# One modulation column per attention unit, and an overflow block that shares the last expert's weights

## Chip, core and metric

The kernel runs on one core of a Trainium2 chip. The metric is the device time of one execution in microseconds, as the median of several runs; lower is better.

## What is computed

Two layers of a transformer-like block over 512 tokens (256 context tokens and 256 latent tokens, width 1024, all in float32). What matters here is the second half of a layer, a mixture of experts, and the modulation that each layer draws from a condition vector:

```python
sh1, sc1, g1, sh2, sc2, g2 = split(silu(c) @ w_ada + b_ada, 6)
...
g_sel = argmax(h @ w_rg + b_rg)                       # one of 4 groups
top_v, top_i = top_k(e_logits_of_group, 2)            # 2 of its 8 experts
w = softmax(top_v) * p_g
for each expert e of 32:
    hid = silu(h @ w_gate[e]) * (h @ w_up[e]) * w[e]
    y = y + hid @ w_down[e]
x = x + g2 * y
```

In layer 0 all 512 tokens go through the experts (1024 assignments to 32 experts), in layer 1 only the 256 latent tokens.

## The kernel before

The program is written out by hand for five engines, each with its own instruction stream; semaphores alone order them. SyncE issues nearly all DMAs, in program order: a load whose buffer isn't free holds up all loads behind it. TensorE (`pe`) takes its products in a fixed order.

**Layer 0's attention and the modulation columns.** After the projections, layer 0 has 48 attention units: 32 of the first mixer, then units 32 to 47 of the differential one. In each, TensorE transposes the unit's probabilities (`turn`, the matmuls of L785), makes the scores of the unit after next, multiplies the values of the unit before, and adds a slice of the merge of the three branches (8 products of 512 columns in units 32 to 39, 4 in units 40 to 47). VectorE takes the row maxima (`peak`, L2025), normalises the probabilities, copies the result and multiplies one merged tile. Between them it computes a part of the modulation: 28 columns of `silu(c) @ w_ada`, each as two multiply-and-sum instructions over a tile of 1024 values per partition (`ada_column`, L2124 and L2127), one for each of the two condition vectors. The columns begin at unit 25 (`COLUMN_FROM`), one per unit; in the units of `COLUMN_PAIRS` a second call follows. The 29th call closes the last group of four. A column's 512 KB load waits until the column two before it is done. `half_load(0)`, which waits for the last column, stands in SyncE's queue ahead of the load of `mo2`, a 2 MB weight unit for the third branch, which is multiplied after the attention.

**Layer 0's experts.** Each expert has 64 rows of room (`C`); rows over that go to overflow blocks. The loop runs over `NB[0]` = 33 blocks: places 0 to 31 hold experts 0 to 31, and block 32 is the first overflow block with the weights of whichever expert overflows first. Further overflow blocks go through a serial loop (`extra`), entered only if their count, read from `meta`, asks for it. Per block, TensorE does 16 up products (`do_up`), every second block a transpose of the next gathered rows (`gather_turn`), the down products of the block before (`do_down`) and two transposes of the hidden rows (`do_hidden`). ScalarE does the tanh and copies, VectorE the products of the hidden rows, GpSimd issues the gathers of token rows and the scatters of results. SyncE loads 3 MB per block into 6 slots for gate and up weights and 8 for down weights: place e waits for the up products of place e - 6. The last two blocks' gate and up weights come in quarters, so that the products can start earlier.

Row and weight tables (`idx`, `dest`, `wslot`) are built at the start of the stage with small matmuls (`slots`, `targets`), evacuated by VectorE. Then TensorE waits for all its PSUM tiles (`all_empty`), runs nine filling matmuls that nobody reads (`keep_busy(PS[2], 9)`), and transposes the first gathered rows. The arithmetic for the overflow block (`overflow`, parts 0 to 7) is done by VectorE in blocks 1 to 8, and its tables are built in block 12 (`OVER_AT`).

Of the kernel before, what the change touches and what calls it, by code (L numbers as in the profile page):

```python
# [20 lines left out]
NG, EG, FF = 4, 8, 256  # L21
# [43 lines left out]
for _n, _w in (("tri", 128), ("desc4", NG), ("desc32", NE), ("nth", OVER), ("place0", 64), ("place1", 64), ("block", 16),  # L65
               ("tok", 4), ("dest0", 8), ("dest1", 4), ("half", 1), ("p64", 1)):
    RCON[_n] = (_at, _at + _w)
    _at += _w
# [3 lines left out]
def build(nc, a):  # L72
# [15 lines left out]
    with ctx:  # L88
# [60 lines left out]
        slot_over = grid(arena[:, 29744:29804], OVER)  # L149
# [8 lines left out]
        rt = sb("routing", [128, 1500])[:, :]  # L158
        rat = [0]

        def rtile(n, dt=f32):
            rat[0] += n
            assert rat[0] <= 1500, rat[0]
# [16 lines left out]
        cmp15 = grid(whats[:, 0:OVER * NE], OVER)  # L180
        ov15 = rtile(16)
        meta = [rtile(16, i32) for _ in range(2)]
# [26 lines left out]
        h2_issued = sem("h2_issued")  # L209
# [20 lines left out]
        LAYER0 = {"mask_ready": 4, "rank_full": 1, "chosen_ready": 1, "gexp_in": 1, "gexp": 1, "what_ready": 1, "tables_ready": 2, "over_ready": 1, "over_tables": 1,  # L230
# [62 lines left out]
        def loads_of_slot(l, e):  # L293

            return e // NSLOT + 1 + l * len(range(e % NSLOT, NB[0], NSLOT))
# [4 lines left out]
        def downs_of_slot(l, e):  # L300

            return e // NDOWN[l] + 1 + (len(range(down_slot(1, e), NB[0], NDOWN[0])) if l and down_slot(1, e) < NDOWN[0] else 0)
# [100 lines left out]
        def _(pe):  # L403
# [197 lines left out]
            for l in range(DEPTH):  # L601
# [348 lines left out]
                if l == 1:  # L950
# [123 lines left out]
                    nx = pe.value_load(meta[l][0:1, 15:16], min_val=0, max_val=OVER)  # L1074
                    with pe.If(nx > 0):
# [39 lines left out]
                        with pe.If(nx > 1):  # L1115
                            with pe.Fori(1, OVER) as j:
# [4 lines left out]
                def slots(name, ready, n):  # L1121
# [5 lines left out]
                    for m in range(2):  # L1127
                        for t in range(TT):
                            first, final = (m, t) == (0, 0), (m, t) == (1, TT - 1)
                            if n == NE:  # L1130
                                for g in range(GS):
                                    last = mm(ps[C * g:C * g + C, 0:NE // GS], place[l][:, m, t, 0:C], what[l][:, m, t, g:n:GS], first, final)
# [19 lines left out]
                all_empty()  # L1152
# [40 lines left out]
                def do_up(e):  # L1193
                    pe.wait_ge(gu_ready[e % NSLOT], 32 * loads_of_slot(l, e))
# [6 lines left out]
                    up_products(e % 2, gu[e % NSLOT], s["gu_full"], quarter_ready[NB[l] - 1 - e] if e >= NB[l] - 2 else None, e == 0)  # L1201
# [7 lines left out]
                def do_down(e):  # L1209
                    pe.wait_ge(wd_ready[down_slot(l, e)], 16 * downs_of_slot(l, e))  # L1210
# [1894 lines left out]
```

## Time and profile before

| | us |
|---|---|
| median of 3 runs | 1482.37 (1482.2, 1482.37, 1487.47) |
| the profiled execution | 1488.79 |
| its span, first to last instruction | 1486.9 |
| TensorE busy | 1398.5 (94%) |
| VectorE busy | 779.7 (52%) |
| ScalarE busy | 366.1 (25%) |
| GpSimd busy | 177.4 (12%) |

All durations below come from the one profiled execution, which took 6.4 us longer than the median run. TensorE's clock has two levels, 1.2 and 2.4 GHz, given in the profile as a granted clock of 0.50 and 1.00; its mean was 0.982. Shares of busy time are averages over stages with different limits, so the rows further down are taken from single stretches. A matmul in float32 shows as two records in a count (18 records for nine matmuls).

### The profile page before, as it was taken

How to read it: one execution, taken by the hardware profiler on the slowest of the kernel's cores; microseconds unless marked ns; L12 is line 12 of the kernel's file. 1: busy time of each engine (PE TensorE's matmuls, PEld its weight loads, DVE VectorE, ACT ScalarE, POOL GpSimd, SP SyncE). 2: the span in 40 equal slices, each digit the busy share in tenths (PEclk: the TensorE clock that was granted, in tenths of full speed). 3: DMA queues.
4: the chain of work that ended last, by engine and by line, in shares of the span. 5: the costliest groups of instructions: out<-in, count | busy, mean ns of one | idle time of the engine just before them, and what ended most of it. 6: DMA issues, size and time to landing. Idle time of an engine off the chain costs nothing.

```text
span 1486.9 us, 19017 instructions
## 1 busy us (share of the span) xinstructions
PE 1398.5 (94%) x7438; PEld 802.7 (54%) x7438; DVE 779.7 (52%) x1710; ACT 366.1 (25%) x795; POOL 177.4 (12%) x118
## 2 busy tenths in 40 slices
PE   5999999999999999989998788999999999999886
PEld 3444445554444445565554437744678876666553
DVE  2579944568886963433211117894853444344323
ACT  4112314432223002222221224141443203000001
POOL 0021521000012120012221210152000110000000
PEclk9999999999999999999999999999999999999989
DMA  9303120144524348199999989232523479999995
GB/s 380 157 36 110 60 110 4 57 150 157 188 100 185 126 198 353 49 348 408 418 419 420 421 340 367 93 114 87 207 103 142 170 300 384 388 420 419 420 421 206
DMA packets 59980, 350.76 MB, mean 236 GB/s; under 512 B 8436, under 2 KB 15220, under 8 KB 28400
## 3 DMA queue, kind: packets, MB, share of 16 engines
q1 hardware_dynamic: 54288, 338.99, 57.5%
q0 software_dynamic: 5024, 8.40, 1.5%
q10 hardware_dynamic: 576, 2.10, 0.4%
q8 instruction: 62, 1.02, 0.3%
q14 instruction: 30, 0.25, 0.0%
HBM read 346.57 MB, written 11.80 MB: 241 GB/s over the span
## 4 chain that ended last, share of the span: by engine, by line
PE 79%; DMA 8%; DVE 5%; SPq 4%; ACT 2%; issue 1%; DVEq 0%; POOLq 0%; ACTq 0%
PE bank L439 75%; DMA arena<-w_up_in 7%; SPq L2857 2%; ACT arena L1278 2%; PE bank L785 2%; SPq L2871 1%; DVE arena L1739 1%; PE bank L539 1%; PE bank L1161 1%; DMA x<-x_in 1%; DVE arena L2127 1%; DVE am L2025 0%; DVE arena L2124 0%; PE bank L1181 0%; DMA arena<-y 0%
## 5 line engine op out<-in xcount | busy, mean ns | idle before, releaser
L439 PE MATMUL bank<-arena 128*128 128x512 f32 (+12 forms) x5944 | 1233.0, 443 | 30.5 <-DMA arena<-w_up_in 19.0
L439 PEld LDWEIGHTS bank<-arena 128*128 128x128 f32 (+4 forms) x5944 | 663.0, 162 | 512.6 <-issue 386.2
L1278 ACT ACTIVATE arena<-bank 128x512 f32<-128x512 f32 (+5 forms) x423 | 202.3, 499 | 919.8 <-PE bank L439 814.3
L1739 DVE SCALAR_TENSOR_TENSOR arena<-arena,bank 64x256 f32<-64x256 f32 (+2 forms) x121 | 57.7, 479 | 266.3 <-ACT arena L1278 192.7
L1739 DVE SCALAR_TENSOR_TENSOR arena<-arena,early 128x512 f32<-128x512 f32 (+1 forms) x254 | 177.5, 772 | 0.4
L2025 DVE TENSOR_REDUCE am<-bank 128x1 f32<-128x512 f32 (+1 forms) x96 | 55.5, 598 | 129.7 <-PE bank L439 129.4
L2658 POOL TENSOR_TENSOR arena<-arena 128x512 f32<-128x512 f32 (+1 forms) x32 | 39.1, 1226 | 442.1 <-DVE arena L1739 442.1
L1278 ACT ACTIVATE arena<-bank,am 128x512 f32<-128x512 f32 (+1 forms) x96 | 58.6, 613 | 90.1 <-DVE am L2028 89.9
L2697 POOL DMA_INDIRECT y<-arena,routing x33 | 33.0, 999 | 180.3 <-ACT arena L1278 180.3
L785 PEld LDWEIGHTS bank<-con,arena 128*128 128x128 f32 x240 | 29.9, 142 | 38.3 <-issue 21.0
L785 PE MATMUL bank<-con,arena 128*128 128x128 f32 x240 | 39.1, 278 | 7.3 <-DVE arena L2040 4.7
L2124 DVE SCALAR_TENSOR_TENSOR arena<-arena 128x1024 f32<-128x1024 f32 x28 | 34.1, 1218 | 5.6 <-DMA arena<-adaT_in 5.6
L2127 DVE SCALAR_TENSOR_TENSOR arena<-arena 128x1024 f32<-128x1024 f32 x28 | 36.3, 1295 | 0.0
L439 PE MATMUL bank<-con 128*128 128x128 f32 x186 | 27.4, 307 | 6.0 <-DVE x L1822 5.3
L539 PE MATMUL bank<-con,arena 128*128 128x128 f32 x112 | 16.5, 298 | 16.2 <-ACT arena L1278 16.0
L2617 POOL TENSOR_TENSOR arena<-arena 128x512 f32<-128x512 f32 (+1 forms) x2 | 15.8, 7876 | 130.3 <-ACT small L1278 130.3
L1278 ACT ACTIVATE arena<-x 128x1024 f32<-128x1024 f32 x14 | 14.8, 1055 | 63.2 <-DVE x L2263 47.4
L2087 DVE SCALAR_TENSOR_TENSOR arena<-arena 128x1024 f32<-128x1024 f32 x20 | 29.6, 1482 | 0.0
L2261 DVE TENSOR_TENSOR arena<-bank,arena 128x512 f32<-128x512 f32 x12 | 8.3, 692 | 40.4 <-PE bank L439 40.4
L439 PEld LDWEIGHTS bank<-con 128*128 128x128 f32 x186 | 25.6, 220 | 6.7 <-DVE x L1822 5.5
L1278 ACT ACT_TABLE_LOAD x22 | 28.2, 1283 | 4.1 <-DVE small L1877 1.2
L2526 DVE COPY arena<-bank 128x128 f32<-128x128 f32 x33 | 9.6, 292 | 36.5 <-PE bank L1181 36.2
(207 smaller groups left out, 813.3 us busy)
## 6 DMA issues: line engine op xcount, KB each, us to landing
arena<-w_gate_in SPq DMA_DIRECT2D x61, 1024.0 KB
arena<-w_up_in SPq DMA_DIRECT2D x61, 1024.0 KB
arena<-w_down_in SPq DMA_DIRECT2D x45, 1024.0 KB, 16.7
arena<-mg_in SPq DMA_DIRECT2D x12, 2048.0 KB, 7.6
arena<-adaT_in SPq DMA_DIRECT2D x40, 512.0 KB, 3.6
arena<-adaT_in SPq DMA_DIRECT2D x16, 1024.0 KB, 7.5
arena<-ada_in SPq DMA_DIRECT2D x6, 2048.0 KB, 14.8
arena<-mo_in SPq DMA_DIRECT2D x6, 2048.0 KB, 7.8
```

The source lines that it names most:

```text
L439: return nc.tensor.matmul(out, w, rhs, start=start, stop=stop)
L539: last = nc.tensor.transpose(ps[:, 128 * k:128 * k + 128], src[:, 512 * half + 128 * k:512 * half + 128 * k + 128], ident)
L785: last = nc.tensor.transpose(PS[6][:, kt * 128:kt * 128 + 128], src[:, kt * 128:kt * 128 + 128], ident)
L1278: return nc.scalar.activation(out, in_, fn, **kw)
L1739: return V.scalar_tensor_tensor(out, in0, sc, in1, op0=op0, op1=op1)
L2025: ins = V.reduce_max(am[:, c + m:c + m + 1], PS[b][:, 0:nk], AX.X)
L2087: ins = V.scalar_tensor_tensor(w[:, m, :], w[:, m, :], 1.0, silu_at[l][:, vs - 1, :], op0=MUL, op1=MUL, accum_out=ada[la][:, c_, vs - 1:vs])
L2124: V.scalar_tensor_tensor(column_product, w, 1.0, grid(silu_at[l][:, 0, :], m), op0=MUL, op1=MUL, accum_out=ada[l][:, c_, 0:1]).then_inc(dv ...
L2127: V.scalar_tensor_tensor(w, w, 1.0, grid(silu_at[l][:, 1 - l, :], m), op0=MUL, op1=MUL, accum_out=ada[l][:, c_, 1 - l:2 - l]).then_inc(dve ...
L2658: G.tensor_tensor(yt[c][:, q0:T], yt[c][:, q0:T], gt8[:, c, q0:T], op=ADD).then_inc(s[done], 1)
L2697: pool.indirect_dma_start(out=yd[l][:, :], out_offset=bass.IndirectOffsetOnAxis(ap=to, axis=0), in_=yy[0:64 + C, p, :], in_offset=None, bo ...
L2857: sp.dma_start(to, src).then_inc(gu_ready[j], 16)
```

## The change

- `COLUMN_PAIRS` of layer 0 becomes units 32 to 39 (it was 32 to 47): units 40 to 45 make one call each, and the 29th call falls into unit 45 instead of unit 42.
- The `all_empty` and the nine filling matmuls ahead of the first `gather_turn` are removed. TensorE waits for two PSUM tiles there, and for the others only behind the first transposes.
- Places 20 to 31 of layer 0 get their expert at run time: the first expert that overflows, if it is one of 20 to 31, changes places with expert 31. VectorE computes the swap (`late_swap`) in blocks 4 to 7, the row tables of places 20 to 31 are built anew in block 15 (with 5 filling matmuls of their own), and SyncE reads each of these places' expert from a table into a register before it loads the weights.
- Block 32 uses the weights of place 31, which are in their slots. Its own 3 MB load is removed. Places 30 and 31, no longer 31 and 32, come in quarters.
- If the first expert that overflows is below 20, nothing is swapped, block 32 is empty, and all overflow goes through the serial loop.
- The overflow arithmetic of parts 3 to 7 moves from blocks 4 to 8 to blocks 16 to 20, its tables from block 12 to block 22.

```diff
-COLUMN_PAIRS = (range(32, 48), ())
+COLUMN_PAIRS = (range(32, 40), ())
...
-OVER = 15
+OVER = (16, 15)
+LATE = 20
+LATE_AT = 15
...
-OVER_AT = 12
+OVER_AT = 22
...
-                all_empty()
                 pools["d"] = (1,)
...
                 def do_up(e):
-                    pe.wait_ge(gu_ready[e % NSLOT], 32 * loads_of_slot(l, e))
+                    if e < NE:
+                        pe.wait_ge(gu_ready[e % NSLOT], 32 * loads_of_slot(l, e))
...
-                    up_products(e % 2, gu[e % NSLOT], s["gu_full"], quarter_ready[NB[l] - 1 - e] if e >= NB[l] - 2 else None, e == 0)
+                    up_products(e % 2, gu[min(e, NE - 1) % NSLOT], s["gu_full"], quarter_ready[NE - 1 - e] if NE - 2 <= e < NE else None, e == 0)
...
-                    down_products(e % 2, wd[down_slot(l, e)], s["y_full"])
-
-                keep_busy(PS[2], 9)
+                    down_products(e % 2, wd[down_slot(l, min(e, NE - 1))], s["y_full"])
+
+                for bank in (2, 3):
+                    pe.wait_ge(empty[newest[bank][0]], newest[bank][1])
                 gather_turn(0)
+                pe.wait_ge(empty["a"], len(number["a"]))
+                pe.wait_ge(empty["d"], len(number["d"]))
                 for e in range(NB[l]):
                     do_up(e)
...
+                    if e == LATE_AT:
+                        pe.wait_ge(s["over_ready"], seen(l, "over_ready", 1))
+                        slots("late_slots", 1, NE - LATE)
+                        targets("late_targets", NE - LATE)
...
+                def late_swap(part):
+
+                    if part == 0:
+                        step(V.tensor_scalar(c32[3], cum[5], 0.0, None, ALU.is_le))
+                        step(V.reduce_sum(fat, c32[3], AX.X))
+                        step(V.tensor_scalar(fat, fat, float(NE - 1), None, ALU.min))
+                        step(V.tensor_scalar(shift, fat, LATE - 0.5, None, ALU.is_lt))
...
+                        V.tensor_copy(late, late_f).then_inc(late_ready, 1)
...
                     hidden_copy(e)
...
-                    if 1 <= e <= 8:
+                    if 1 <= e <= 3:
                         overflow(e - 1)
+                    elif 4 <= e <= 7:
+                        late_swap(e - 4)
+                    elif LATE_AT < e <= LATE_AT + 5:
+                        overflow(e - LATE_AT + 2)
...
+                        if e // GS + 2 == LATE // GS:
+                            pool.wait_ge(s["tables_ready"], seen(l, "tables_ready", 3))
                         gather(e // GS + 2)
...
+                def source(n_, e):
+                    if l == 1 or e < LATE:
+                        return a[n_][l, e]
+                    if e not in late_e:
+                        late_e[e] = sp.value_load(late[0:1, e - LATE:e - LATE + 1], min_val=0, max_val=NE - 1)
+                    return a[n_][l][bass.ds(late_e[e], 1)].rearrange("e p n -> p e n")
...
+                    if l == 0 and e == LATE:
+                        sp.wait_ge(late_ready, 1)
-                    if e < NB[l] - 2:
+                    if e < NE - 2:
                         for to, src in gu_pairs(e):
                             sp.dma_start(to, src).then_inc(gu_ready[j], 16)
...
-                    sp.wait_ge(s["gu_full"], NE - NSLOT + 1)
-                    sp.wait_ge(s["y_full"], NE - NDOWN[0] + 1)
-                    gate_, up_, down_ = block_loads(0, down_slot(0, NE))
-                    expert_quarters(2, [gate_, up_], quarter_ready[0])
-                    sp.dma_start(*down_).then_inc(wd_ready[down_slot(0, NE)], 16)
                     sp.wait_ge(s["gu_full"], 28)
                     load(n)
```

## Rows read from the trace of the kernel before

**Rows 1.** the page's chain that ended last, shares of the span by engine and line

```profile
PE bank L439 75%; DMA arena<-w_up_in 7%; SPq L2857 2%; ACT arena L1278 2%; PE bank L785 2%; SPq L2871 1%; DVE arena L1739 1%; PE bank L539 1%; PE bank L1161 1%; DMA x<-x_in 1%; DVE arena L2127 1%; DVE am L2025 0%; DVE arena L2124 0%; PE bank L1181 0%; DMA arena<-y 0%
```

**Rows 2.** timeline of TensorE (start us, us, line, operation), layer 0's attention units 41 to 46

```profile
428.33 0.38 PE L785 MATMUL bank<-con,arena 128*128 128x128 f32 x2
...
435.93 1.08 PE L785 MATMUL bank<-con,arena 128*128 128x128 f32 x4 [2.08 <-DVE arena L1739]
...
451.66 0.38 PE L785 MATMUL bank<-con,arena 128*128 128x128 f32 x2
...
457.46 0.38 PE L785 MATMUL bank<-con,arena 128*128 128x128 f32 x2
...
462.82 0.60 PE L785 MATMUL bank<-con,arena 128*128 128x128 f32 x4
```

**Rows 3.** timeline of VectorE in the same stretch

```profile
429.53 1.22 DVE L2124 SCALAR_TENSOR_TENSOR arena<-arena 128x1024 f32<-128x1024 f32 x1
...
430.68 2.28 DVE L2127 SCALAR_TENSOR_TENSOR arena<-arena 128x1024 f32<-128x1024 f32 x1
...
432.96 1.28 DVE L2025 TENSOR_REDUCE am<-bank 128x1 f32<-128x512 f32 x2
...
442.24 0.74 DVE L2025 TENSOR_REDUCE am<-bank 128x1 f32<-128x256 f32 x2
...
447.70 0.75 DVE L2025 TENSOR_REDUCE am<-bank 128x1 f32<-128x256 f32 x2
```

**Rows 4.** timeline of SyncE's DMA issues in the same stretch

```profile
447.36 0.43 SPq L2761 DMA_DIRECT2D arena<-mo_in  x1
```

**Rows 5.** windows: stretch, length, busy time of five engines, granted clock, DMA share, GB/s

```profile
645.00:650.00 5.00, 4.25 (x43) 4.10 (x44) 0.66 (x5) 0.00 (x0) 1.53 (x2) 0.50 0.56 145
```

**Rows 6.** timeline of all engines, start of layer 0's experts

```profile
647.50 0.33 SPq L2857 DMA_DIRECT2D arena<-w_gate_in  x1
...
647.72 3.83 PE L439 MATMUL bank<-con 128*128 128x128 f32 x18 [0.68 <-DVE routing L2497]
...
651.39 1.04 PE L1161 MATMUL bank<-con,arena 128*128 128x128 f32 x8
...
652.55 3.67 PE L439 MATMUL bank<-arena 128*64 128x256 f32 x32
```

**Rows 7.** windows as in rows 5, two later stretches of the expert stage

```profile
660.00:680.00 20.00, 20.00 (x154) 11.08 (x152) 5.79 (x23) 4.78 (x12) 4.07 (x4) 1.00 0.95 379
...
680.00:720.00 40.00, 40.00 (x298) 21.41 (x296) 15.17 (x48) 10.84 (x28) 9.19 (x9) 1.00 1.02 419
```

**Rows 8.** timeline of SyncE's DMA issues, the first load of place 8

```profile
668.40 0.33 SPq L2857 DMA_DIRECT2D arena<-w_gate_in  x1
```

**Rows 9.** timeline of TensorE (PEld: its weight loads), end of layer 0's experts

```profile
862.08 5.39 PE L439 MATMUL bank<-arena 128*64 128x256 f32 x40 [1.44 <-DMA arena<-w_up_in]
...
867.40 0.33 PE L1181 MATMUL bank<-con,arena 64*128 64x64 f32 x2
...
870.27 0.63 PEld L439 LDWEIGHTS bank<-arena 128*64 128x64 f32 x8 [0.25 <-DMA arena<-w_up_in]
...
873.80 0.33 PE L1181 MATMUL bank<-con,arena 64*128 64x64 f32 x2
...
881.31 0.34 PE L1181 MATMUL bank<-con,arena 64*128 64x64 f32 x2
...
882.08 1.94 PE L439 MATMUL bank<-down_more,arena 128*64 128x512 f32 x8 [0.43 <-issue]
```

**Rows 10.** timeline of SyncE's DMA issues, last expert loads of layer 0

```profile
832.75 2.12 SPq L2857 DMA_DIRECT2D arena<-w_up_in  x1
...
859.33 2.16 SPq L2871 DMA_DIRECT2D down_last<-w_down_in  x1
...
862.56 0.35 SPq L2838 DMA_DIRECT2D arena<-w_gate_in  x1
```

**Rows 11.** timeline of TensorE, second table of the overflow block, in block 12

```profile
732.95 1.12 PE L439 MATMUL bank<-routing,arena 128*64 128x32 f32 x32 [0.26 <-DVE routing L2491]
```

More of the change, by code:

```diff
@@ L64 @@
 _at = 0
-for _n, _w in (("tri", 128), ("desc4", NG), ("desc32", NE), ("nth", OVER), ("place0", 64), ("place1", 64), ("block", 16),
+for _n, _w in (("tri", 128), ("desc4", NG), ("desc32", NE), ("nth", 16), ("place0", 64), ("place1", 64), ("block", 16), ("expert", NE),
                ("tok", 4), ("dest0", 8), ("dest1", 4), ("half", 1), ("p64", 1)):
@@ L179, in build @@
         spread1 = whats[:, 480:736]
-        cmp15 = grid(whats[:, 0:OVER * NE], OVER)
-        ov15 = rtile(16)
-        meta = [rtile(16, i32) for _ in range(2)]
+        cmp15 = [grid(whats[:, 0:n_ * NE], n_) for n_ in OVER]
+        ov15 = rtile(17)
+        meta = [rtile(17, i32) for _ in range(2)]
+        late = rtile(NE - LATE, i32)
         idx, dest, wslot = rtile(NE // 2, i32), rtile(NE, i32), rtile(NE)
@@ L300, in downs_of_slot @@
         def downs_of_slot(l, e):
-            return e // NDOWN[l] + 1 + (len(range(down_slot(1, e), NB[0], NDOWN[0])) if l and down_slot(1, e) < NDOWN[0] else 0)
+            return e // NDOWN[l] + 1 + (len(range(down_slot(1, e), NE, NDOWN[0])) if l and down_slot(1, e) < NDOWN[0] else 0)
         def wait_apart(eng, sm, value):
@@ L1115, in _ @@
                         with pe.If(nx > 1):
-                            with pe.Fori(1, OVER) as j:
+                            with pe.Fori(1, OVER[1]) as j:
                                 with pe.If(nx > j):
@@ L1129, in slots @@
                             first, final = (m, t) == (0, 0), (m, t) == (1, TT - 1)
-                            if n == NE:
+                            if n != 16:
                                 for g in range(GS):
-                                    last = mm(ps[C * g:C * g + C, 0:NE // GS], place[l][:, m, t, 0:C], what[l][:, m, t, g:n:GS], first, final)
+                                    last = mm(ps[C * g:C * g + C, 0:n // GS], place[l][:, m, t, 0:C], what[l][:, m, t, g:n:GS], first, final)
                             else:
@@ L1257, in _ @@
                     with pe.If(nx > X0 + 1):
-                        with pe.Fori(1, OVER - X0) as j:
+                        with pe.Fori(1, OVER[0] - X0) as j:
                             with pe.If(nx > j + X0):
@@ L1640, in _ @@
                         with act.If(nx > 1):
-                            with act.Fori(1, OVER) as j:
+                            with act.Fori(1, OVER[1]) as j:
                                 with act.If(nx > j):
@@ L2287, in _, with late_rows @@
                 extra_, total, before = c32[2], c32[3], c32[3]
+                n_late = NE - LATE
+                fat, shift, rest = col[0][:, 0:1], col[0][:, 1:2], col[0][:, 2:3]
+                hot_late = c32[3][:, LATE:NE]
+                late_f, late_x = ov15[:, 0:n_late], c32[3][:, 0:n_late]
+                masks = grid(bigs[:, 768:768 + 2 * nt * n_late], 2 * nt)
+                moved = grid(bigs[:, 896:896 + 2 * nt * n_late], 2 * nt)
+                def late_rows(r):
+                    return r.unsqueeze(1).to_broadcast([128, 2 * nt, n_late])
@@ L3021, in tables @@
     tok_ = np.arange(128)[:, None] + 128 * np.arange(4)
-    for n_, v in (("desc4", np.arange(NG, 0, -1)), ("desc32", np.arange(NE, 0, -1)), ("nth", np.arange(OVER)),
+    for n_, v in (("desc4", np.arange(NG, 0, -1)), ("desc32", np.arange(NE, 0, -1)), ("nth", np.arange(16)), ("expert", np.arange(NE)),
                   ("place0", rank_at), ("place1", np.arange(64)), ("block", np.arange(1, 17)),
```

116 lines of the change are left out of this document (76 added, 40 removed).

## Prediction

> **What bounds the kernel now.** I read the chain of waits first: three quarters of the span is TensorE in the helper that issues every matmul, and the largest other share is the expert weights' DMA [rows 1]. So the question for each part of the change is whether TensorE or the weight stream is last in its stage. I then went through the timeline at the three places that the change touches: the last attention units of layer 0, the start of the layer-0 experts, and their end.
>
> In the last eight units of layer 0's second attention, TensorE does little merging per unit and VectorE is last. A unit begins at its transposes. From unit 41 to unit 44 TensorE took 451.66 - 428.33 = 23.33 us, with a wait of 2.08 us on VectorE inside [rows 2]; the undisturbed units 44 and 45 took 5.80 and 5.36 us. VectorE is the reason: with two modulation columns unit 41 took it 442.24 - 432.96 = 9.28 us, and with one column unit 42 took 5.46 us (to 447.70) [rows 3].
>
> The expert stage of layer 0 has two regimes. At first TensorE is full and the stream is not: 379 GB/s in 660 to 680 us, 419 GB/s from 680 on [rows 7]. A load waits until its slot is free, so the saturated part begins when place 8 is released, at 668.40 us [rows 8], that is when place 2 has been multiplied. From there on the stream is the limit: the up weights of place 30, issued at 832.75 us, were still being waited for at 862.08 us [rows 9, 10].
>
> **Part 1: one column per unit from unit 40.** Call 28, which closes the last group, moves from unit 42 to unit 45; units 40 to 42 lose a second column or its closing step, 43 and 44 gain a column. If TensorE sets the pace, unit 41 takes 5.36 us (as unit 45, the same token tile), unit 42 at most the same (it has no larger products), unit 43 at most 5.80: 16.5 instead of 23.33, a gain of 6.8 us. VectorE then needs 5.46 us for a one-column unit [rows 3], and up to 5.9 (9.28 less the second column, which from its first product to its last took 432.96 - 429.53 = 3.4 us in unit 40) where the reduced tile is wider. That is 27.3 to 29.5 us over five units, against about 28.1 for TensorE: nearly level. I take 0.3 us for small waits and book **-6.5 us** (bounds -7.0 and -1).
>
> What the move takes along: the first transposed half of the row units and the load of "mo2" behind it were issued together right after column 27, the latter at 447.36 us [rows 4]. They would now follow unit 44, some 6 us later. The 2 MB need 5 us at 419 GB/s [rows 7], and two attention units and eight gate columns stand ahead of the product that reads them, so it costs nothing. Without that cover it would be those 6 us.
>
> VectorE and GpSimd can collide. The second column's product over tile 40 took 2.28 us, its first product 1.22 [rows 3]; GpSimd was adding a merged tile at the time. The Trainium skill (SBUF - State Buffer, "Who interferes with whom") says that VectorE and GpSimd share one port pair, that whoever comes first holds it for a whole instruction and that the other blocks. By that rule each remaining column could still be hit; the rows show only that it happens, and rival B prices it.
>
> **Part 2: the nine filling matmuls ahead of the first gather's transposes.** The transposes need the gathered rows, which were there when SyncE issued its next load at 647.50 us [rows 6]. TensorE instead ran the fillers from 647.72 us for 3.83 us and began the transposes at 651.39 [rows 6]: the fillers are on the path, not in a wait. They are slow because the granted clock was 0.50, the 1.2 GHz level, over 645 to 650 us [rows 5]: 18 records of 213 ns. Without them the transposes begin near 647.7 and take twice 1.04 us, until 649.8. The clock was back at its 2.4 GHz level at 651.39, after some 3.6 us of continuous work; I assume the same, since TensorE is as busy as before. Place 0 (3.67 us at the full clock [rows 6]) then runs 1.5 us at half rate and 2.9 at full rate and ends at 654.2 instead of 656.2: **-2.0 us**. If the clock stays low through all of place 0, it ends at 649.8 + 7.3 = 657.1: +0.9. Both ends count for the range. The gain lasts, because the release of place 8 follows it and the stream still has gaps before that.
>
> The Trainium skill speaks against this removal: TensorE: Matmul & The Clock Gate, "The HAM clock gate", says that the low clock is the default and that activity releases it. By it, fillers buy the full clock, and without them part 2 would come out at the +0.9 of rival C. Here the fillers themselves run at the low clock, 3.83 us of work that nobody reads [rows 6].
>
> **Part 3: no weights for place 32.** Three megabytes leave the stream, 3.15 MB / 419 GB/s = 7.5 us. That isn't the gain. Before, the last weights landed while TensorE still worked on place 31. Now the chain after place 31's last quarter, waited for until 870.27 us, is: end of its up products, half gather, down 30, hidden 31 at 873.80 us, all as before [rows 9]; then up 32 without a wait. From the start of such an up to the next hidden transposes took 867.40 - 862.08 = 5.32 us, and from there to the down products 882.08 - 881.31 = 0.77 [rows 9]. So down 32 begins at 873.80 + 0.33 + 5.32 + 0.77 = 880.22 instead of 882.08: -1.86 us. What is late next is TensorE's own order. Place 30 now also comes in quarters; whether smaller pieces land a little later no row shows alone. I take 0.2 us (0 to 0.5): **-1.6 us**.
>
> For that the overflowing expert must sit in place 31. The counts of the reference's own inputs, routed as it routes, give one expert of layer 0 above its 64 rows: expert 29, with 77. It changes places with 31, one block suffices, and the loop for more blocks isn't entered.
>
> **What I cost at nothing.** The late tables add 5 fillers and two groups of 32 records at block 15; such a group took 1.12 us [rows 11], so about 3.4 us on TensorE, while the over tables leave block 12. At that time the stream is behind, so TensorE has spare time; if it had none, 3.4 us less the 2.2 that leave block 12. The swap's 25 small VectorE instructions lie where VectorE was busy 15.17 of 40 us [rows 7]. Twelve register reads go into SyncE's queue with the loads of places 20 to 31 behind them. One such read with its waits took 862.56 - 859.33 - 2.16 = 1.07 us [rows 10], while the queue held 29 us of work [rows 9, 10]; hidden, or 12.8 us if the queue ran dry. GpSimd's gather for places 20 and 21 waits for tables that are ready one block earlier.
>
> **Sum.** -6.5 - 2.0 - 1.6 = -10.1 us. Of the profiled execution's 1488.8 us that leaves 1478.7. This execution is 6.4 us slower than the median 1482.37, and none of my three places is a rare event of it: the VectorE work, the fillers and the order at the end are in every execution. So I move the median by the same: **1472.3 us**.
>
> **Rivals.**
> A, the forecast, 0.62: 1469 to 1475.
> B, VectorE stays last in units 40 to 44, 0.13. For it: five columns in a row at near level, and collisions with GpSimd of 2.28 - 1.22 = 1.06 us each. Against: most of GpSimd's additions would meet the reductions from PSUM. Price: five collisions, 5.3 us of the 6.5 given back; 1477.6.
> C, the clock stays low after the removed fillers, 0.10: part 2 becomes +0.9; 1475.2.
> D, SyncE's queue runs dry at the register reads, 0.04. It decides only if less than 1.07 us of transfers is queued; 29 us speak against it. Then +12.8: 1485.1, slower than before.
> E, the change doesn't do what it says: an expert below place 20 overflows and its block goes through the loop for more blocks, 0.03. A serial block is 7.5 us of weights, about 5.5 of TensorE and the gather and scatter, some 20 us in all, in place of the gain of 1.6: 1494.
> The runs of before lie at 1482.2, 1482.4 and 1487.5; that the changed kernel's median falls with an upper group has 0.08: 1477.5.
>
> **How the numbers follow.** The likeliest is A, 1472.3. The range is 1468.5 to 1478: it takes in B, C and the upper group and leaves out D, E and the tails. A measurement of this kernel can tell about 0.5%, 7.4 us, from no change: nearly all of A and a part of C are faster by more than that, 0.65; B, the upper group, the rest of A and C and D lie within, 0.32; E is slower, 0.03.
>
> **What would show it.** Part 1: units 41 to 43 at 5.4 to 5.8 us each, no wait of 2 us on VectorE and no half clock there. Part 2: the first transposes right after SyncE's load that waits for the gather, not 3.9 us behind it, and place 0 done 6.7 us behind it instead of 8.7. Part 3: no dynamic load after place 31's, down 32 about 9 us after down 30. I am wrong if VectorE still ends last in unit 43, if the clock stays at 0.50 through place 0, or if the stream has gaps after place 20.

## The result, and the profile after

| | before | after |
|---|---|---|
| median of 20 runs each | 1483.80 us | 1475.95 us |
| lowest to highest | 1481.39 to 1488.63 | 1474.03 to 1482.20 |
| profiled execution, time (span) | 1488.79 (1486.9) | 1476.42 (1474.6) |

The ratio is 0.9949, with a 95% interval of 0.9940 to 0.9958: a gain of 7.6 us, between 6.2 and 8.9. The forecast was a gain of 10.1 us, to 1472.3; the time lies inside the range of 1468.5 to 1478, 3.7 us above the likeliest. Of these, 1.4 us are the base: the kernel before has 1483.80 us over 20 runs, where the prediction had 1482.37 over three. Seen by the 0.5% of the prediction it is just on the side of "faster".

The two profiled spans differ by more, 12.3 us. Start times in the two timelines cut the span into stages. The third row of numbers is a second profiled execution of the changed kernel (run *after_again*, below):

| stage | before | after | after again | predicted change |
|---|---|---|---|---|
| start to unit 41 | 428.33 | 427.21 | 427.96 | 0 |
| units 41 to 45 | 34.49 | 28.57 | 28.56 | -6.5 |
| unit 46 to SyncE's load that waits for the gather | 184.68 | 184.40 | 184.41 | 0 |
| that load to the first load of y rows (all experts) | 240.21 | 237.21 | 236.80 | -3.6 |
| first load of y rows to VectorE's first use | 4.91 | 7.30 | 6.36 | 0 |
| rest (layer 1) | 594.26 | 589.91 | 587.88 | 0 |

I take the last row not to be the change. Layer 1's work is what it was, but its length varied between 587.5 and 594.3 us over the thirteen profiled executions of this study, and 594.0 was also reached by a kernel with the change (*early_fill*, below). Much of that goes with half clock, which falls at other places in each execution: for the same 3644 matmul records of that stage TensorE was busy 557.3 us in the profile of before and 551.6 in the shortest. Windows of the kernel before and of *after_again*, 16 us each from the last part of layer 1's experts (stretch, length, busy time of PE, PEld, DVE, ACT, POOL, granted clock, DMA share, GB/s):

```profile
1432.00:1448.00 16.00, 16.00 (x104) 10.04 (x100) 2.99 (x8) 0.60 (x1) 0.00 (x0) 0.57 1.01 421
```
```profile
1424.00:1440.00 16.00, 14.01 (x142) 8.58 (x134) 4.80 (x12) 0.97 (x2) 0.00 (x0) 0.95 1.01 418
```

TensorE was granted 0.57 of its clock there in the one and 0.95 in the other: 104 matmuls against 142 in the same 16 us. So the difference of the spans must be read by stages, and the first row (1.1 us before anything changed) and the last are left out.

**Units 41 to 46.** The timeline of TensorE after; it answers to [rows 2]:

```profile
427.21 0.38 PE L788 MATMUL bank<-con,arena 128*128 128x128 f32 x2
...
434.33 4.12 PE L442 MATMUL bank<-arena 128*128 128x128 f32 x12 [0.53 <-DVE arena L2065]
...
440.22 4.56 PE L442 MATMUL bank<-arena 128*128 128x128 f32 x16 [0.70 <-DVE arena L2065]
444.62 0.38 PE L788 MATMUL bank<-con,arena 128*128 128x128 f32 x2
...
455.78 0.49 PE L788 MATMUL bank<-con,arena 128*128 128x128 f32 x3
```

The wait of 2.08 us on VectorE is gone; two small ones of 0.53 and 0.70 us on its copy of a unit's result (L2065) have come. VectorE in the same stretch, against [rows 3]:

```profile
431.53 1.22 DVE L2135 SCALAR_TENSOR_TENSOR arena<-arena 128x1024 f32<-128x1024 f32 x1
...
432.67 1.22 DVE L2138 SCALAR_TENSOR_TENSOR arena<-arena 128x1024 f32<-128x1024 f32 x1
...
433.90 0.28 DVE L2065 COPY arena<-bank 128x128 f32<-128x128 f32 x1
...
439.79 0.29 DVE L2065 COPY arena<-bank 128x128 f32<-128x128 f32 x1
...
445.27 0.29 DVE L2065 COPY arena<-bank 128x128 f32<-128x128 f32 x1
```

From copy to copy VectorE takes 5.89 and 5.48 us. Both products of a column take 1.22 us; none of them meets GpSimd any more, as the two of 2.28 us did in the profile of before, at 430.68 and 440.02 us: GpSimd's additions now fall beside the reductions from PSUM, at 434.86 to 436.12 us for instance.

The half clock is gone here as well. Behind the wait of 2.08 us the kernel before ran at 0.50 from 436.0 to 442.8 us; the changed kernel keeps 1.00 throughout. One window of each, before and after:

```profile
440.00:441.00 1.00, 1.00 (x2) 0.34 (x1) 1.00 (x3) 0.00 (x0) 1.00 (x1) 0.50 0.84 283
```
```profile
440.00:442.00 2.00, 1.78 (x10) 1.38 (x11) 1.97 (x6) 0.00 (x0) 1.25 (x1) 1.00 0.48 145
```

It was not what made these units long: in *place32_alone*, below, which has two columns per unit too, the clock was low for only about half as long (437.0 to 440.5 us), and units 41 to 45 took 34.48 us all the same. VectorE set the pace.

**The start of the experts.** TensorE after, to be read beside [rows 6]; SyncE's load that waits for the gather is at 640.18 us:

```profile
640.30 1.94 PE L1163 MATMUL bank<-con,arena 128*128 128x128 f32 x8 [1.12 <-DMA arena<-h,routing]
642.17 5.62 PE L442 MATMUL bank<-arena 128*64 128x256 f32 x32
```
```profile
643.00:646.00 3.00, 3.00 (x16) 1.66 (x14) 0.00 (x0) 0.00 (x0) 0.99 (x1) 0.50 1.03 429
646.00:649.00 3.00, 1.79 (x16) 0.90 (x12) 0.72 (x2) 0.92 (x3) 0.00 (x0) 0.98 1.02 414
```

The transposes begin 0.12 us behind that load, not 3.89. But they run at half rate, and so does most of place 0: the second fence, windows after, has the clock at 0.50 until 646 us. Place 0 is done 642.17 + 5.62 - 640.18 = 7.6 us behind the load, where before it was 8.7 and the forecast 6.7.

**The end of the experts.** TensorE's last quarter of place 31 and down 32 after, against [rows 9], and the chain of waits behind them (start, us, what):

```profile
861.94 1.08 PE L442 MATMUL bank<-arena 128*64 128x256 f32 x8 [0.16 <-DMA arena<-w_up_in]
...
871.76 1.94 PE L442 MATMUL bank<-down_last,arena 128*64 128x512 f32 x8 [0.38 <-DVE arena L2583]
```
```profile
875.12 2.26 DMA y<-arena,routing
...
878.07 6.60 DMA arena<-y
```

From the last quarter to down 32 it is 9.82 us now, 11.81 before: the predicted chain, 2.0 us shorter. What no step of the prediction has is the last line: VectorE waits 6.60 us from SyncE's second load of y rows. The same piece of the chain before was

```profile
888.10 4.50 DMA arena<-y
```

### The profile page after: what moved, and what is told of

Same layout as the page of the kernel before. It is cut to its first block, busy times and chain, and to the rows that moved or that the text cites. A ratio compares the mean times of both kernels' runs of the same rounds, so it can differ in the third digit from the quotient of the medians.

```text
span 1474.6 us, 19245 instructions
## 1 busy us (share of the span) xinstructions
PE 1391.2 (94%) x7494; PEld 799.9 (54%) x7494; DVE 783.0 (53%) x1738; ACT 366.1 (25%) x795; POOL 175.2 (12%) x118
## 4 chain that ended last, share of the span: by engine, by line
PE 80%; DMA 10%; DVE 4%; SPq 2%; ACT 2%; issue 1%; DVEq 0%; POOLq 0%; ACTq 0%
PE bank L442 75%; DMA arena<-w_up_in 9%; ACT arena L1289 2%; PE bank L788 2%; SPq L2939 1%; DVE arena L1750 1%; PE bank L542 1%; PE bank L1163 1%; SPq L2953 1%; DMA x<-x_in 0%; DMA arena<-y 0%; DVE am L2036 0%; PE bank L1183 0%; SPq L2905 0%; DVE arena L2138 0%
```

## Experiments

Each kernel was timed beside the kernel before on the same chip, and profiled. As the times of one kernel spread over several microseconds, the stages of the profile carry the verdicts and the ratios are the check on them. A stage has a spread of its own: the expert stage took 240.21 us in the profile of before and 241.01 in *columns_alone*, which does the same work there.

### Part 1 alone

```diff
-COLUMN_PAIRS = (range(32, 48), ())
+COLUMN_PAIRS = (range(32, 40), ())
```

> The kernel before with part 1 alone: one modulation column per unit from unit 40, everything else as it was. The recorded step books -6.5 us (bounds -7.0 and -1). The trace of the changed kernel has units 41 to 45 in 28.6 us instead of 34.5, so by it -5.9 us here, and the same turn times to 0.05 us. The rival (VectorE stays last) gives -1.2 us and a wait of a microsecond or more before the copies of units 42 to 44. Everything behind unit 46 should stand as in the kernel before: fillers of 3.8 us, place 0 done 8.7 us behind SyncE's load that waits for the gather, last weights waited for, down 32 some 11.8 us behind the start of place 31's last quarter. The wait for the rows of y at the end of layer 0 should be the 4.5 us of before if it belongs to part 3 or to the earlier end of the stream there.

Measured: ratio 0.9956 (0.9939 to 0.9973), which is -6.5 us. Units 41 to 45 took 28.56 us, as in the changed kernel to 0.01 us. Part 1 is worth 5.93 us, in every execution that has it, and independent of the other parts. The rows of y were waited for 5.04 us: that wait does not follow from part 1.

### Part 2 alone

```diff
-                all_empty()
                 pools["d"] = (1,)
...
-                keep_busy(PS[2], 9)
+                for bank in (2, 3):
+                    pe.wait_ge(empty[newest[bank][0]], newest[bank][1])
                 gather_turn(0)
+                pe.wait_ge(empty["a"], len(number["a"]))
+                pe.wait_ge(empty["d"], len(number["d"]))
```

> The kernel before with part 2 alone: the nine filling matmuls and the wait for all banks ahead of the first gather's transposes are gone. The recorded step says -2.0 us (clock back after as much continuous work as with the fillers), its other bound, rival C, +0.9 us (clock low through all of place 0). The trace of the changed kernel lies between: place 0 done 7.6 us behind SyncE's load instead of 8.7, the load of place 8 some 1.1 us earlier, so -1.1 us. Which of the three is read from the granted clock in the windows of one microsecond behind the first transposes, and from the load of place 8. If the stream's end decides, the gain at place 8 should be there unchanged at the last quarter of place 31.

Measured: ratio 0.9984 (0.9967 to 1.0002), -2.4 us and not told from nothing by times alone. By the trace place 8's load comes 18.72 us behind the load that waits for the gather, 2.2 us sooner than the 20.90 before; that looks like the whole recorded gain. At the first load of y rows only 0.7 us of it is left (239.52 against 240.21), which is within the spread of that stage. The clock was back by 651 us, 4 us behind the load at 647.05, sooner than in the changed kernel.

### Part 3 alone

The edit is the changed kernel with `COLUMN_PAIRS = (range(32, 48), ())` and with the lines of part 2 above taken back.

> The changed kernel with part 1 and part 2 taken back (two columns in units 40 to 42, the nine fillers and the wait for all banks): part 3 alone, the late tables and block 32 with the weights of place 31. The recorded step says -1.6 us; the trace of the changed kernel has down 32 9.8 us behind the start of place 31's last quarter instead of 11.8, so -2.0 us up to there. Behind it the two theories differ. If the longer wait for the rows of y (6.6 us in the changed kernel, 4.5 before) follows from part 3, because the weight stream now ends earlier and the queues stand idle before the scatters, the wait is over 6 us here too and the whole is about 0. If it was chance of one execution, the wait is 4.5 us and the whole -2.0 us. A loss over 1 us would mean that the late tables or the register reads in SyncE's queue cost something; then the stream should show a gap after place 15.

Measured: ratio 0.9988 (0.9973 to 1.0004), -1.8 us and by times alone not told from nothing either. The last quarter to down 32 is 9.82 us, as in the changed kernel, and the stage of the experts 239.08 us. The rows of y took 5.43 us from first load to first use, 0.5 more than in the three kernels without part 3. So a longer wait does come with part 3, but not the 2.4 us of the changed kernel's first profile. Neither theory was right as it stood.

### Part 2 taken back in the changed kernel, and the changed kernel again

> The changed kernel with part 2 taken back: the nine fillers and the wait for all banks stand again ahead of the first gather's transposes. By the recorded step it is 2.0 us slower than the changed kernel; by the kernel with part 2 alone, 1.1 us (its first loads of y rows came 239.5 us behind the load that waits for the gather, in the kernel before 240.2); by rival C 0.9 us faster. Place 8's load should come 21 to 22.3 us behind the load that waits for the gather, as in the three traced kernels with the fillers (20.9, 21.8, 22.3), against 18.7 and 19.8 without.

> The changed kernel once more, as it is, beside the next three on one chip. Two things are open in it. The wait from SyncE's first load of y rows to VectorE's first use of them was 7.3 us in its first profiled execution, 5.4 in the kernel with part 3 alone and 4.9 to 5.0 in the three kernels that keep place 32's weights. If 7.3 belongs to the change, it is over 7 here too; if half a microsecond belongs to part 3 and the rest to that one execution, it is 5.4 to 5.6. And the stages should repeat: 28.6 us for units 41 to 45, place 8's load 19 to 20 us behind the load that waits for the gather.

Measured on one chip: *after_again* 1476.09 us, ratio 0.9928 (0.9908 to 0.9949); *fillers_back* 1478.43 us, ratio 0.9948 (0.9929 to 0.9967). The fillers cost 2.3 us by these medians, whose intervals overlap, and 238.78 - 236.80 = 2.0 us by the stage of the experts. Against the kernel before, whose median on this chip is 1486.49 us, the changed kernel gains 10.7 us here, more than the 7.6 of the first measurement, though the two intervals overlap. The kernel before was not profiled on this chip, so no stage says where the difference lies. With what came before, this stage has now been traced for each combination:

| load behind the gather to first load of y rows | with the fillers | without |
|---|---|---|
| weights for place 32 loaded | 240.21, 241.01 | 239.52 |
| not loaded (part 3) | 239.08, 238.78 | 237.21, 236.80 |

Part 2 is 1.1 us in the upper line and 1.9 in the lower, part 3 is 1.7 with the fillers and 2.5 without. Together they are 240.6 - 237.0 = 3.6 us, the recorded 2.0 + 1.6. The wait for the y rows was 6.36 us in *after_again* and 6.52 in *fillers_back*: neither the 5.4 to 5.6 nor the 7 and more that were thought possible.

Place 8's load came 22.06 us behind the load that waits for the gather in *fillers_back*, and 19.99 in *after_again*. How the granted clock lay there, from windows of 0.25 us (us ahead of that load at which it fell to 0.50, us behind it at which 1.00 was back, and place 8's load behind it):

| | fell | back | place 8 |
|---|---|---|---|
| with the fillers: before | 3.3 | 3.5 | 20.90 |
| columns_alone | 1.1 | 5.7 | 21.83 |
| fillers_back | 0.8 | 6.1 | 22.06 |
| place32_alone | 0.2 | 6.6 | 22.29 |
| without: fillers_out | 3.0 | 3.8 | 18.72 |
| after | 0.9 | 6.0 | 19.79 |
| after_again | 0.5 | 6.4 | 19.99 |

The rows for it, of *fillers_out*, whose load is at 647.05 us, and of the changed kernel, whose load is at 640.18 (its return is shown above):

```profile
646.00:647.00 1.00, 0.87 (x17) 0.69 (x14) 0.00 (x0) 0.00 (x0) 0.66 (x1) 0.50 0.37 91
651.00:653.00 2.00, 2.00 (x22) 1.27 (x20) 0.00 (x0) 0.00 (x0) 0.00 (x0) 1.00 1.00 414
```
```profile
638.00:639.00 1.00, 0.97 (x32) 0.97 (x32) 0.28 (x2) 0.00 (x0) 0.69 (x2) 1.00 0.16 66
```

In these seven traces the clock comes back the later, the later it fell, and the fillers make no difference to that. At a like fall, place 8's load is 2.2 us sooner without them: 18.72 against 20.90, and 19.8 to 20.0 against 21.8 to 22.3. (Of the three traces with more register reads, below, two go the same way; in *after_reads_4* the clock fell 0.4 us ahead and was back after 3.0.)

Why place 8's 2.2 us did not arrive whole: windows of the first 40 us behind the load that waits for the gather, of the kernel before and of *columns_alone* (both with fillers), of *fillers_out*, of the changed kernel, and of the next experiment's kernel:

```profile
647.50:687.50 40.00, 38.22 (x286) 24.04 (x288) 9.64 (x36) 8.51 (x23) 7.10 (x7) 0.96 0.97 379
```
```profile
641.19:681.19 40.00, 38.21 (x279) 23.92 (x280) 9.37 (x36) 7.97 (x21) 7.09 (x7) 0.93 0.94 369
681.19:841.19 160.00, 147.62 (x1091) 80.69 (x1091) 33.67 (x94) 36.23 (x92) 34.50 (x34) 0.97 1.02 419
```
```profile
647.05:687.05 40.00, 38.44 (x280) 21.78 (x282) 10.59 (x39) 9.46 (x25) 7.08 (x7) 0.95 0.99 390
```
```profile
640.18:680.18 40.00, 38.44 (x274) 21.87 (x274) 10.44 (x39) 9.02 (x24) 7.10 (x7) 0.93 0.98 386
680.18:840.18 160.00, 149.15 (x1158) 82.94 (x1156) 37.59 (x119) 35.20 (x89) 34.57 (x34) 0.97 1.02 419
```
```profile
640.39:680.39 40.00, 38.44 (x296) 22.30 (x296) 11.72 (x46) 9.60 (x25) 7.62 (x8) 1.00 1.00 402
```

From 40 us on the stream moves 419 GB/s in every kernel, so only what it moved more in the first 40 us is a lead. 386 against 369 to 379 is 0.3 to 0.7 MB, at 419 GB/s an estimate of 0.7 to 1.6 us. The traces with part 3 bear it out: 364 and 366 GB/s (*place32_alone*, *fillers_back*) go with a stage of 239.08 and 238.78 us, 386 and 387 (*after*, *after_again*) with 237.21 and 236.80, and 402 (the kernels with early fillers, next) with 235.74 to 236.06. Place 8's load is a point in a stretch in which the stream runs below its rate, not at zero, so an earlier point moves fewer bytes than its time says.

### Fillers where TensorE waits anyway

```diff
                 def targets(name, n):
                     ps = begin("d", (name, l))
+                    if name == "targets":
+                        keep_busy(ps, 9)
+                        pe.wait_ge(s["what_ready"], seen(l, "what_ready", 1))
...
-                pe.wait_ge(s["what_ready"], seen(l, "what_ready", 1))
                 targets("targets", NE)
...
                 for bank in (2, 3):
                     pe.wait_ge(empty[newest[bank][0]], newest[bank][1])
+                keep_busy(PS[2], 5)
                 gather_turn(0)
```

> The changed kernel with other fillers put into waits that TensorE has anyway: nine small matmuls in the 2.0 us for which it waits for the target columns, five in the 1.1 us for which it waits for the first gather. If the clock comes back by continuous work, it is back at or shortly after the first transposes: they take 1.0 us instead of 1.9 and place 0 3.7 us instead of 5.6, so -2.8 us against the changed kernel at place 8's load and at the end of layer 0, 1473.1 us if the changed kernel has 1475.95. If the clock follows something else, it stays low until the same time and the kernel has the changed kernel's time. If the fillers overrun the waits (14 of 213 ns at the half clock are 3.0 us), they cost up to 1 us.

> The changed kernel with fourteen fillers inside the waits ahead of the gather, once more, now beside the changed kernel. In its first trace the clock never fell there and place 8's load came 17.2 us behind the load that waits for the gather, 2.6 us sooner than in the changed kernel; the first loads of y rows came 1.5 us sooner. If that holds it is 1.5 us faster than the changed kernel; if the stream takes the gain back by the end, it has the same time.

Measured: 1476.17 us the first time (ratio 0.9940, 0.9917 to 0.9964), by times not told from the changed kernel; the second time, on one chip with *after_again*'s 1476.09, 1473.03 us (0.9912, 0.9892 to 0.9933). The timeline of TensorE in *early_fill_again*:

```profile
636.13 2.27 PE L442 MATMUL bank<-con 128*128 128x128 f32 x18
638.34 1.15 PE L442 MATMUL bank<-routing,arena 128*64 128x64 f32 x32
639.41 1.38 PE L442 MATMUL bank<-con 128*128 128x128 f32 x10
640.63 1.04 PE L1165 MATMUL bank<-con,arena 128*128 128x128 f32 x8
641.80 3.67 PE L442 MATMUL bank<-arena 128*64 128x256 f32 x32
```

and the stretch ahead of the gather, by windows, in *early_fill_again* and in the changed kernel:

```profile
634.00:640.00 6.00, 5.50 (x93) 5.10 (x92) 2.88 (x12) 0.00 (x0) 2.23 (x2) 1.00 0.77 302
```
```profile
634.00:640.00 6.00, 2.68 (x68) 2.26 (x67) 2.71 (x12) 0.00 (x0) 2.24 (x2) 0.94 0.73 292
```

In the changed kernel TensorE is busy 2.68 of 6 us ahead of the gather's landing and the clock falls just then; with the fillers it is busy 5.50 and the clock stays. Transposes and place 0 have the full rate, place 8's load comes 17.2 us behind the load that waits for the gather in both traces instead of 19.8 and 20.0, and the stage of the experts is 235.74 and 236.06 us, 1.1 us shorter than the changed kernel's. The rate of 402 GB/s in the first 40 us is the lead: 16 GB/s by 40 us is 0.64 MB, an estimate of 1.5 us. The expected 2.8 us was again the time at place 8 and not the lead of the stream. The medians differ by 3.1 us; 1.1 of it is this stage and some 0.9 the wait for the y rows, below, and the rest is within the spread of six runs, as the intervals of the two ratios overlap.

### The wait for the y rows

All thirteen traces were then set side by side: the first load of y rows by SyncE, VectorE's first use, and the instruction packets between 0.5 us ahead of that load and 3.0 us behind it, from the view of transfers.

| kernel | wait, us | instruction packets there |
|---|---|---|
| before, columns_alone, fillers_out | 4.91, 5.04, 4.99 | none |
| place32_alone, early_fill, early_fill_again | 5.43, 5.55, 5.43 | one of 8 KB |
| after_again, fillers_back | 6.36, 6.52 | one of 8 KB |
| after | 7.30 | one of 8 KB, one of 16 KB |

The view of transfers of the changed kernel, 876.89 to 880.39 us (queue, kind: packets, MB, share of 16 engines):

```profile
q8 instruction: 1, 0.02, 2.2%
q14 instruction: 1, 0.01, 1.3%
```

Part of the longer wait lies in SyncE itself. Between its first two loads of y rows it pauses 0.05 us without the 8 KB packet and 0.34 with it, in all traces of either kind; the chain of waits of the kernel before, and of the changed kernel:

```profile
888.04 0.05 issue
```
```profile
877.73 0.34 issue
```

The 0.3 us are over half of what *place32_alone* and the kernels with early fillers lose, and a small part of the rest. And one 8 KB packet goes with 5.4 to 5.6 us in three traces and with 6.4 to 6.5 in two, so the packet alone doesn't set the size.

Part 3 gives SyncE register reads, and with them a longer program, so its program may be loaded at another point. The test is to lengthen it further and to leave all else alone:

```diff
                         late_e[e] = sp.value_load(late[0:1, e - LATE:e - LATE + 1], min_val=0, max_val=NE - 1)
+                        if e < LATE + 4:
+                            sp.value_load(late[0:1, e - LATE:e - LATE + 1], min_val=0, max_val=NE - 1)
```

> The kernel with the early fillers and four more register reads in SyncE's queue, ahead of the loads of places 20 to 23 (each expert's number read twice). They change two things: SyncE spends some 4 us more on reads while the queue of transfers is full, and its program is some 30 instructions longer before the end of layer 0. In the three kernels with part 3 one 8 KB instruction packet lands 2.7 us behind the first load of y rows, in the middle of them, and those rows take 5.4 to 7.3 us; in the three without, none lands there and they take 4.9 to 5.0. If that packet and the place of SyncE's program are the cause, the packet moves and the rows take 4.9 to 5.0 us here; if the earlier end of the weight stream is the cause, they take 5.4 or more, wherever the packet falls. By rival D (the reads show when the queue runs dry) the stream would show a gap behind place 20 and some 4 us be lost; by the recorded step nothing is lost.

> The changed kernel with nothing but four more register reads in SyncE's queue, ahead of the loads of places 20 to 23. In the seven traces with part 3 an 8 KB instruction packet landed 2.5 to 2.8 us behind the first load of y rows, and VectorE waited 5.4 to 7.3 us for the rows, except in the one with four more reads (4.9 us, packet 18.7 us ahead of the first load). If the place of SyncE's program is the cause, the wait is 4.9 to 5.1 us here, 1.4 to 2.4 less than in the two executions of the changed kernel (6.4 and 7.3), and the kernel is that much faster: about 1474.5 beside 1476. If the early fillers had to do with it, the wait stays above 5.4. If the reads cost something, the stream shows it behind place 20.

> The same with two more reads instead of four: six recorded SyncE instructions, where the packet came five behind the first load of y rows. It should come at about the first load or just ahead of it. If the wait depends on whether SyncE's program is fetched between the loads, it is 4.9 to 5.5 us here; if the number of reads has nothing to do with it, it is 5.4 to 7.3 as in the changed kernel.

> The same with one more read: three recorded SyncE instructions, so the packet should come some two or three instructions behind the first load of y rows, sooner than 2.5 us and still among the loads. If the fetch delays the rows that are under way, the wait is over 5.4 us here as well.

Measured: *early_fill_reads* 1473.47 us (ratio 0.9914, 0.9896 to 0.9933), no packet in the stretch, wait 4.93 us. *after_reads_4* 1477.59 us (0.9949, 0.9930 to 0.9968), no packet, 4.84 us. *after_reads_2* 1475.72 us in one run, no packet, 5.02 us. *after_reads_1* 1474.82 us in one run: the 8 KB packet is gone from the stretch as well, but one of 16 KB lies there, 0.2 us ahead of the first load, and the wait is 6.96 us. Its chain of waits and its view of transfers, 878.06 to 881.56 us:

```profile
878.95 6.55 DMA arena<-y
```
```profile
q8 instruction: 1, 0.02, 1.9%
```

So the stream's earlier end is not the cause: it ends just as early in the kernels with more reads, and the wait is that of before. In thirteen of thirteen traces the wait is at most 5.04 us without an instruction packet among the y loads and at least 5.43 with one; the edits that lengthen SyncE's program move the packet and the wait together. That the packet holds up the rows, and doesn't only come with what does, is argued from this and not shown by itself.

*after_reads_4* shows the same at the step before. There the last scatter to y, issued at 874.36 us, was followed by the load at 878.31, 3.95 us later, and in *after_reads_2* it was 4.26; in the eleven others 2.3. The timelines of GpSimd and SyncE, and the view of transfers at 874.3 to 876.5 us, of *after_reads_4*:

```profile
874.36 0.98 POOL L2762 DMA_INDIRECT y<-arena,routing  x1 [1.60 <-ACT arena L1289]
```
```profile
878.31 1.76 SPq L3064 DMA_DIRECT2D arena<-y  x4
```
```profile
q8 instruction: 1, 0.02, 3.5%
q14 instruction: 1, 0.01, 1.2%
```

The 8 KB packet is not it: one lies 0.6 to 0.9 us behind that scatter's issue in all thirteen traces. What only these two have is a 16 KB packet 1.6 us behind it, in the middle of the scatter's own packets. Most of those came by 1.9 us, as in the other traces; the last five of each scatter came 2.8 to 3.6 us behind the issue. In the changed kernel the 16 KB packet came at 1.9 us, past the scatter's, and the scatter took 2.3 us. In that execution of *after_reads_4* the longer scatter takes away 1.7 us of what the shorter wait had given, and the 1.5 us expected of *after_reads_4* were not to be seen. The reads themselves cost nothing that the stream shows: its 160 us behind the first 40 hold 419 GB/s with twelve reads, as shown above, and with sixteen.

## Why the prediction was right, and where it was not

**Part 1: right, 5.9 instead of 6.5 us.** The step that was off is "I take 0.3 us for small waits". They are 0.53 + 0.70 = 1.23 us. TensorE's own time for units 41 to 43 is 17.41 - 1.23 = 16.2 us, 0.3 below the 16.5 booked; VectorE, at 5.89 and 5.48 us per unit, is a little behind it. "Nearly level" was right, and level means that both ends appear as waits. Rival B did not come: the price it rested on, a column's product held up by GpSimd, appears in no unit after. By the Trainium skill (SBUF - State Buffer, "Who interferes with whom") such a collision could still come; in this trace every column product of these units is at 1.22 us.

**Part 2: right in sign, 1.1 and 1.9 us where 2.0 were booked, with two steps wrong.** The first is a size: "The clock was back after some 3.6 us of continuous work; I assume the same". That the removal doesn't move the clock's return is right, but the 3.6 us belonged to the one execution that I read: there the clock had fallen 3.3 us ahead of the load that waits for the gather and was back 3.5 us behind it, and nearly so in *fillers_out*. In the changed kernel it fell 0.9 us ahead and was back 6.0 us behind, so place 0 took 5.62 us and was done 1.1 us sooner than in the profile of before instead of 2.0, between the forecast and rival C. The three other kernels with the fillers have the late return too (5.7 to 6.6 us), and beside them place 8's load is 2.2 us sooner, as booked; that the two first profiles show half of it is chance of the execution of before. The second wrong step is "the gain lasts, because the release of place 8 follows it": it counts time where the stream counts bytes, and 1.1 and 1.9 us were left. The rule of the Trainium skill (TensorE: Matmul & The Clock Gate, "The HAM clock gate"), that activity releases the clock, agrees with *early_fill*, where TensorE was busy in its waits and the clock stayed at 1.00: fillers do buy the clock, if they stand in waits ahead of the work. The nine fillers on the path bought nothing: with them the clock was back no sooner than without, and the stage of the experts got shorter when they went, against rival C.

**Part 3: right, 1.7 to 2.5 us where 1.6 were booked.** The chain from the last quarter to down 32 fell by 1.99 us, the booked 1.86 and a little; the 0.2 us for smaller pieces isn't needed. That 7.5 us of stream are not the gain held: TensorE's own order was late next, as the last quarter waited only 0.16 us for its weights.

**The step that was missing.** "Twelve register reads ... hidden" was true of the time that the reads take, rival D with its dry queue did not come, and the overflow block went as described. What I didn't ask is what a longer program of SyncE does further on. The wait behind the first load of y rows grew by 0.5 to 2.4 us, in the two profiles of the changed kernel by 1.4 and 2.4 us. That is most of the difference: with the mean of these two, -5.9 - 0.3 - 3.6 + 1.9 = -7.9 us by stages, against the -7.6 of the runs, where the forecast had -6.5 - 2.0 - 1.6. The -0.3 is the stretch between unit 46 and the gather, 184.68 us in the profile of before and 184.39 to 184.52 in the twelve others, which I take for chance of that one execution; without it the sum is -7.6.

**The base.** The median of three runs that I started from, 1482.37 us, was 1.4 us below that of twenty. I also took the profiled execution's 6.4 us over the median to lie outside my three places and moved the median by the sum. That held but for the early clock described above: of those 6.4 us some 4.4 lay in layer 1 (594.26 us, the longest of thirteen, with 589.9 in their middle) and 1 ahead of unit 41. The time lies inside the range because the range took in rivals B and C and the upper group; what made it longer than the forecast was none of these.

What stays open: how one instruction packet of 8 or 16 KB comes to hold up rows by up to 2 us. The view gives a packet 1.3 to 2.2% of 16 engines over 3.5 us, an estimate of 0.7 to 1.2 us of a single engine, where the waits grew by 0.5 to 2.4 us. It also stays open which engine's program the packets belong to; and why the 16 KB packets fall among the y loads in some executions and ahead of them in others.

## What to carry to other kernels

Where a stream of weights is the limit, price an earlier start by the bytes that it moves in the stretch before the stream saturates, not by the time at which one load is issued. Put filling matmuls into waits that TensorE has in any case, ahead of the work that needs the clock: *early_fill_again*, which does so, had the expert stage 1.1 us shorter and ran at 1473.03 us beside 1476.09 for the changed kernel (intervals that overlap) and 1486.49 for the kernel before. And when an edit adds instructions to a queue engine, look at every short wait on a transfer further down in the program: the cost may appear there, and not where the instructions stand.

## What the runs showed of the hardware

The view of transfers lists packets of instructions (8 KB in queue q14, 16 KB in q8) among those of the data, and waits for data are longer where they meet: for two loads of 512 KB VectorE waited 4.8 to 5.0 us without an instruction packet beside them and 5.4 to 7.3 us with one, and a last scatter took 4.0 and 4.3 us instead of 2.3 with a 16 KB packet among its own. The Trainium skill (Runtime: NRT & Kernel Launch, "Instruction fetch mechanics") says that each engine fetches its code through its own DMA queue while it runs, and that the cost is mostly hidden. Here it was not quite hidden: SyncE paused 0.34 instead of 0.05 us between two loads where the 8 KB packet came, and the rows that VectorE waited for came later still. In the runs with more reads the packet moved, and the wait changed with it.

The stages that nothing disturbs repeat closely: from the first of layer 0's 48 attention units to unit 41 it was 207.3 to 207.4 us in all thirteen traces, and units 41 to 45 took 28.56 to 28.57 us in every one with part 1. So a stage of a single profile tells 0.1 us there, while the whole time spreads by 8 us over twenty runs.
